# A hybrid decoder layer on eight cores: two more ring slots, later masks, held first loads

### What does this kernel compute?

```python
h = rmsnorm(x, pre_norm_g)                       # x: 512 tokens x 1024
(q_a, k_cmp, v_cmp, k_slc, v_slc, k_win, v_win, gate_a, z_a,
 q_b, k_b, v_b, z_b) = split(h @ w_in)           # 1024 x 3864
qa = rope(q_a)                                   # 8 heads of 64, 2 key/value groups
kc = compress(rope(k_cmp) + pos, w1, w2)         # silu MLP on blocks of 32, stride 16
vc = compress(v_cmp + pos, w1, w2)
o_cmp = softmax(qa @ kc, finished blocks) @ vc   # 31 compressed tokens
o_slc = softmax(qa @ rope(k_slc), chosen blocks) @ v_slc   # 16 wanted, only 8 exist: all
o_win = softmax(qa @ rope(k_win), window 512) @ v_win
o_a = g[0] * o_cmp + g[1] * o_slc + g[2] * o_win # g = sigmoid(gate_a)
o_b = dilated_mixture(rope(q_b), rope(k_b), v_b) # three bands, mixed by denominators
mixed = concat(o_a * silu(z_a), o_b * silu(z_b))
out = x + rmsnorm(mixed @ w_out, post_norm_g)
```

### Which lines change?

The ring gets two more slots in the part of `sq` that is free after the sum of squares; tiles 20 and 21 are the first in them, and from tile 22 on a load waits for tile k-14. The late constants are issued after tile 25, not after tile 20. In period 9 VectorE does masks 2 and 3 before the compressed scores' chain, and ScalarE their exponentials before that chain's. SyncE waits for x of chunk 0 before it issues anything behind the first three loads. The warm-up has 8 products, not 10. Replacements of `raw[:, k % RAW, ...]` by `raw_tile(k)` in the readers are left out below.

```diff
-RAW, WB = 12, 3
+RAW, LATE_RAW, WB = 12, 2, 3
+LATE_FROM = 20
+
+def slot(k):
+    if k < LATE_FROM:
+        return k % RAW
+    return RAW + k - LATE_FROM if k < LATE_FROM + LATE_RAW else slot(k - RAW - LATE_RAW)
+
+def previous(k):
+    if k < LATE_FROM:
+        return k - RAW
+    return None if k < LATE_FROM + LATE_RAW else k - RAW - LATE_RAW
+
+def fills(k):
+    return sum(slot(j) == slot(k) for j in range(k + 1))
...
-WARM_UP = 10
+WARM_UP = 8
...
+        _, late_raw = overlay(("used", NC + (NC + 4) * S), ("late_raw", LATE_RAW * WIDE))
...
-            eng.wait_ge(w_load[k % RAW], 16 * (k // RAW + 1))
+            eng.wait_ge(w_load[slot(k)], 16 * fills(k))
+
+        def raw_tile(k):
+
+            if slot(k) < RAW:
+                return raw[:, slot(k), :]
+            return late_raw[:, WIDE * (slot(k) - RAW):WIDE * (slot(k) - RAW + 1)]
...
             def load_weights(k):
-                if k >= RAW:
-                    free(sp, k - RAW)
+                if k in (LATE_FROM, LATE_FROM + 1):
+                    sp.wait_ge(sq_summed, 1)
+                elif k >= RAW:
+                    free(sp, previous(k))
...
                 sp.dma_start(raw[:, k, 0:KEYS], w_narrow[k][:, 0:KEYS]).then_inc(first_load[k], 16)
+            sp.wait_ge(x_load[0], 16)
             load_x(1)
...
-                if k == 20:
+                if k == 25:
                     sp.dma_start(cst[:, C_EARLY:C_END], consts[:, C_EARLY:C_END]).then_inc(m_load, 16)
...
+                    exps(2)
+                    exps(3)
                     act.wait_ge(cs_shift, 1)
                     A.activation(cs[:, :, :, :], cs[:, :, :, :], ACT.Exp, scale=SCALE).then_inc(cs_exp, 1)
-                    exps(2)
-                    exps(3)
...
                     norm(0)
+                    mask(2)
+                    mask(3)
                     dve.wait_ge(cs_mm, 1)
...
                         .then_inc(cs_shift, 1)
-                    mask(2)
-                    mask(3)
                     norm(1)
```

More of the change, by code:

```diff
@@ L184, in hymba_kernel @@
         x_load = [sem(f"x_load{i}") for i in range(len(X_PIECES))]
-        w_load = [sem(f"w_load{i}") for i in range(RAW)]
+        w_load = [sem(f"w_load{i}") for i in range(RAW + LATE_RAW)]
         p_load, c_load, m_load, small_load = (sem(n) for n in ("p_load", "c_load", "m_load", "small_load"))
@@ L277, in load_weights @@
                 c = columns(k)
-                sp.dma_start(raw[:, k % RAW, c], src[:, c]).then_inc(w_load[k % RAW], 16)
+                sp.dma_start(raw_tile(k)[:, c], src[:, c]).then_inc(w_load[slot(k)], 16)
             def load_x(i):
@@ L342, in split_high @@
                 c = columns(k)
-                A.activation(r32(w_h[:, p % WB, c]), raw[:, k % RAW, c], ACT.Copy).then_inc(w_hi, 1)
+                A.activation(r32(w_h[:, p % WB, c]), raw_tile(k)[:, c], ACT.Copy).then_inc(w_hi, 1)
             def read_aux(name, dst, scale):
@@ L528, in split_low @@
                 c = columns(k)
-                V.tensor_tensor(r32(w_l[:, p % WB, c]), raw[:, k % RAW, c], w_h[:, p % WB, c], ALU.subtract)\
+                V.tensor_tensor(r32(w_l[:, p % WB, c]), raw_tile(k)[:, c], w_h[:, p % WB, c], ALU.subtract)\
                     .then_inc(w_lo, 1)
@@ L828, in aux @@
                 loaded(pe, k)
-                w = raw[:, k % RAW, :]
+                w = raw_tile(k)
                 bank = AUX_BANK[kind]
@@ L859, in project_out @@
                     for half in range(2):
-                        w = raw[:, TILES.index(("wo", o)) % RAW, 512 * half + cols.start:512 * half + cols.stop]
+                        w = raw_tile(TILES.index(("wo", o)))[:, 512 * half + cols.start:512 * half + cols.stop]
                         last = half_out(half, m_sum[:, o, :], w, ps[:, bank, 0:256], o == 0, o == 7)
```

### What did one profiled run look like?

How to read it: one execution, slowest core, us unless ns; L and a number is a source line. 1 busy time by engine, 2 the same in 40 slices (tenths; PEclk the granted TensorE clock), 3 DMA queues, 4 the chain that set the end, 5 groups by cost and what they waited for, 6 DMA issues and landing times.

```text
span 135.2 us, 2267 instructions; the slowest of 8 cores (133.5 to 135.2 us)
## 1 busy us (share of the span) xinstructions
PE 128.0 (95%) x888; PEld 101.6 (75%) x888; DVE 67.0 (50%) x178; ACT 63.3 (47%) x124; POOL 0.8 (1%) x10
## 2 busy tenths in 40 slices
PE   6999999999999999969999899999999999999980
PEld 6889899999996776638677487686788657886850
DVE  0456695996162274050388658227916509440123
ACT  4356767784094641153062567437547238406030
POOL 2000000000000000000000000000000000000000
PEclk9999999999999999999999999999999999999998
DMA  4999998999992999999999995590640000003102
GB/s 88 201 300 310 282 355 308 326 345 324 323 324 87 220 250 316 333 320 326 345 353 338 347 336 235 70 372 30 136 175 0 5 0 0 2 0 95 65 0 78
DMA packets 9818, 28.13 MB, mean 208 GB/s; under 512 B 1488, under 2 KB 2768, under 8 KB 9808
## 3 DMA queue, kind: packets, MB, share of 16 engines
q1 hardware_dynamic: 9808, 27.99, 65.0%
HBM read 27.72 MB, written 0.26 MB: 207 GB/s over the span
## 4 chain that ended last, share of the span: by engine, by line
PE 75%; DMA 14%; DVE 4%; SPq 2%; ACT 2%; issue 1%; DVEq 0%
PE ps L782 16%; PE ps L784 15%; PE ps L783 15%; PE ps L824 13%; DMA raw<-in_w_wide 8%; DMA raw<-in_w_narrow 6%; PE ps L922 3%; PE ps L908 3%; PE ps L878 3%; DVE w_l L529 2%; ACT w_h L343 1%; SPq L284 1%; PE ps L889 1%; PE ps L912 1%; PE ps L932 1%; PE ps L945 1%
## 5 line engine op out<-in xcount | busy, mean ns | idle before, releaser
L782 PE MATMUL ps<-w_h,x_h 128*128 128x384 f32 (+1 forms) x104 | 39.5, 380 | 1.7 <-DVE w_l L529 1.7
L784 PE MATMUL ps<-w_l,x_h 128*128 128x384 f32 (+1 forms) x104 | 37.7, 363 | 0.0
L783 PE MATMUL ps<-w_h,x_l 128*128 128x384 f32 (+1 forms) x104 | 37.7, 363 | 0.0
L529 DVE TENSOR_TENSOR w_l<-raw,w_h 128x1024 fp32r<-128x1024 f32 (+2 forms) x16 | 16.6, 1040 | 16.8 <-ACT w_h L343 16.8
L782 PEld LDWEIGHTS ps<-w_h,x_h 128*128 128x128 f32 x104 | 19.7, 189 | 6.3 <-DVE w_l L529 2.8
L784 PEld LDWEIGHTS ps<-w_l,x_h 128*128 128x128 f32 x104 | 19.7, 189 | 2.0
L783 PEld LDWEIGHTS ps<-w_h,x_l 128*128 128x128 f32 x104 | 19.7, 190 | 1.4
L343 ACT ACTIVATE w_h<-raw 128x1024 fp32r<-128x1024 f32 (+2 forms) x16 | 14.5, 908 | 9.3 <-DMA raw<-in_w_wide 6.0
L824 PE MATMUL ps<-raw,xs 128*64 128x256 f32 x128 | 14.9, 383 | 0.0
L824 PEld LDWEIGHTS ps<-raw,xs 128*64 128x64 f32 x128 | 8.8, 137 | 4.5 <-issue 0.6
L360 ACT ACTIVATE pt<-ps 128x512 f32<-128x512 f32 x8 | 4.8, 595 | 7.5 <-PE ps L908 7.5
(11 more groups left out here) (173 smaller groups left out, 147.6 us busy)
## 6 DMA issues: line engine op xcount, KB each, us to landing
raw<-in_w_wide SPq DMA_DIRECT2D x40, 512.0 KB, 12.5
raw<-in_w_narrow SPq DMA_DIRECT2D x6, 384.0 KB, 10.1
xin<-in_x_pairs SPq DMA_DIRECT2D x2, 512.0 KB, 10.4
raw<-in_w_narrow SPq DMA_DIRECT2D x4, 192.0 KB, 5.4
xin<-in_x_singles SPq DMA_DIRECT2D x3, 256.0 KB, 6.6
cst<-in_consts SPq DMA_DIRECT2D x1, 480.0 KB, 8.3
xin<-in_x_first SPq DMA_DIRECT2D x1, 260.0 KB, 3.6
gpost<-in_post_g SPq DMA_DIRECT2D x2, 128.0 KB, 3.0
```

The lines of the kernel that those rows point to most:

```text
L529: V.tensor_tensor(r32(w_l[:, p % WB, c]), raw[:, k % RAW, c], w_h[:, p % WB, c], ALU.subtract)\
L782: T.matmul(dst, r32(lh), r32(rh_), start=first, stop=False)
L783: T.matmul(dst, r32(ll), r32(rh_), start=False, stop=False)
L784: return T.matmul(dst, r32(lh), r32(rl), start=False, stop=last)
```

### What were the times without the change?

| what | value |
|---|---|
| median of 3 runs | 137.11 us |
| profiled execution: its time, its span on the slowest core | 137.07 us, 135.2 us |
| spans of the 8 cores | 133.5 to 135.2 us |
| TensorE (PE) busy | 128.0 us, 95% |
| VectorE, ScalarE busy | 67.0 us, 63.3 us |
| moved by DMA | 28.13 MB, mean 208 GB/s |
| wide weight tile | 512 KB, 12.5 us from issue to landing (median of 40) |
| late part of the constants (masks) | 480 KB, 8.3 us to landing |
| granted TensorE clock, 8 cores | 0.991 to 0.998 |
| TensorE's idle time for w_l; for masked scores | 1.7 us in 3 waits; 0.4 us in 1 |

### What did the forecast say?

TensorE, 95% busy, was taken to bound the kernel; 137.1 - 1.17 (kb panel wait) - 0.37 (mask wait) - 0.2 (start) = 135.4 us, range 134.3 to 136.7 us.

### Did it help?

Slower: a run takes 12.6% more time than it did.

| | us | slowest core, profiled |
|---|---|---|
| kernel before, 4 executions | 137.43 (136.98 to 138.0) | 135.2 us, clock 0.996 |
| changed kernel, 4 executions | 154.84 (154.67 to 155.5) | 152.8 us, clock 0.823 |

The ratio is 1.1261 (95% interval 1.1199 to 1.1323). It can't be read as a comparison of alike executions: in each of the four of the changed kernel some cores ran with a reduced TensorE clock, in the four of before none did (its profile has 0.991 to 0.998 on all eight cores; for its other executions the times of 137 to 138 us are the evidence).

The account below looks back on a forecast made before the run.

Parts of the forecast that it names:

- the whole sum: All savings taken from the time before: 137.1 - 1.17 - 0.37 - 0.2 = 135.4 us.
- strongest way to slower: Whole load stream slips by the 2.2 us issue delay, the gap at 14.58 grows by that: 137.8 us; slower 0.05.
- Ring slots and masks: More load slots, later mask loads and an earlier second mask: -1.17 at kb panel 0, -0.37 at the third score product.
- hole in the transfers from 40 to 45 us: DMA at 130 GB/s because the ring was full; two slots fill it with 1 MB, panel some 4 us earlier.
- waits of 1.17 and 0.37 us: TensorE's waits for kb panel 0's split and, at the third score product, for the second mask; both claimed to vanish.
- The start: Held loads and eight warm-up rounds before the first products: -0.2 us, between -0.8 and +0.8.
- the lead that the load stream loses: Loads issued at about 4.2 instead of 2.11 us cost the stream behind perhaps 0.2 MB of its lead.
- lack of company: At the start, the first three loads land a little earlier because the others are held back; no separate size.
- The shorter warm-up: Eight rounds end near 4.3 us, no longer in the way of the first product at 5.22.

### Why was the prediction wrong?

**The outcome.** The forecast was 135.4 us, from 134.3 to 136.7; measured were 154.84 us. The main cause is a fall of TensorE's granted clock from 1.00 to 0.81 on one or more pairs of cores, between 9.2 and 10.0 us after the start in the profiled execution, that lasts to the end. The same execution shows its price: four cores at full clock took 133.9 to 135.0 us, the four others 152.3 to 152.8, and the time is that of the slowest. TensorE was 96% busy, so what its products lost went straight into the time: split products of 384 columns started every 0.197 us instead of every 0.173 (14% more), and 48 float32 products read straight from the ring took 6.53 us instead of 5.40 (21% more).
**The step that failed** is the unspoken one under the whole sum: that every core keeps the full clock that all eight showed in the profile before (0.991 to 0.998). The prediction took each saved microsecond at that clock and held no case with another. Its strongest way to slower was a stream of loads that slips by 2.2 us, 137.8 us; that slip did happen in part (below), but at full clock it is worth 0.6 us and has no share in the 17.

**Is the fall the work of the change?** Not alone. On one chip the unchanged kernel before had it in 6 of 7 executions and took 154.46 us, and ring and masks alone, the hold taken out alone, and the start put into the kernel before alone all took 154.6 to 155.1 there. On a second chip the changed kernel took 136.88 us and before 138.04, on a third 137.03 and 138.64. The hold of the loads goes with a higher rate (70 of 176 pairs of cores with it, 36 of 244 without, more in each of four sessions), so part of the first outcome may be the change's. Of the 70, 36 are from one kernel, with the hold and the old ten warm-up products, which fell in all of its 14 executions. For the changed kernel itself the evidence beyond the first comparison (9 of 16 pairs against 0 of 16) is thin: 8 of 76 against 4 of 112. So why the first comparison had the fall in four of four executions and none before stays open. What about a held start could bring the fall nearer wasn't found either: the fall came before, within and without waits of TensorE.

**Ring slots and masks: right in mechanism, and in size within the interval.** The prediction said that the hole in the transfers from 40 to 45 us would fill, that the kb panel would come early enough for ScalarE to go from the zb read straight to its split, and that the waits of 1.17 and 0.37 us would vanish. With the clock full, the stretch moved 350 GB/s instead of 130, the split followed the read, and both waits are gone. These parts with the old start took 136.26 us against 138.04, ratio 0.9861, -1.8 us (interval -1.2 to -2.7) where -1.54 was forecast. One reading was off without effect: the stretch right behind the hole, 45 to 50 us, moved 240 GB/s and not some 325. The 1.17 us are those of the slowest core; three of the eight cores had no such wait before (their cores took 133.5 to 133.8 us), so the gain is that all cores come to 133.6 to 134.2 us, and the mean over cores fell by less, from 135.08 to 133.94.

**The start: the wrong sign.** The term was -0.2 us, in a range of -0.8 to +0.8. Measured at full clock it is +0.6: 136.88 with the held start and eight warm-up products against 136.26 with the old one. The step that failed here is the lead that the load stream loses, put at 0.2 MB and thought to be paid for by an earlier first product. The first loads don't land earlier for lack of company (x of chunk 0 at 4.36 against 4.33 on the slowest cores, at 3.54 to 4.36 against 3.39 to 4.33 over all eight), the next are issued 2.25 us later, and TensorE of the slowest core waits 1.15 and 0.67 us for weights near 11 and 16 us where it had waited 0.19 and 0.29; seven cores wait near 15 us, where two had. The shorter warm-up did what was said, the first product came up to 0.9 us earlier on cores whose data were there, but not on the slowest (5.29 against 5.22); its eight rounds end at 4.84 us in the profile, not near 4.3. It is the hold that costs: with it taken out and eight products kept, 136.45 us against 136.99 on another chip, executions at full clock alone. So at full clock the whole change is worth -1.2 us on one chip and -1.4 on the other, not -1.7.

### What carries over to other kernels?

Look at the spans and granted clocks of all cores before looking for a reason in the diff: cores of one execution that do the same work in 134 and 153 us name the cause, and no wait does. A kernel that keeps TensorE of all cores 95% busy can lose a fifth of the clock in some executions and not in others, as this one did; compare it on more than one chip, with many executions beside the kernel before, and compare executions at equal clock. Here the first load gained nothing from having the others held back, and the stages behind it waited: try such a hold with the waits of all cores beside it.

### What did the runs show of the hardware?

- The fall to 0.81 takes two neighbouring cores together, and came between 9.2 and 14.0 us after the start in all six profiles that have one: 9.2 to 10.0 us in the changed kernel's, 10 to 10.4 in that with the start alone changed, between 9.8 and 14 with the hold and ten warm-up products. Some executions have means of 0.85 to 0.89 on a pair, so there it came later or was shorter.
- Its frequency differed widely for one and the same kernel: the kernel before had it in 0 of 4, 6 of 7, 0 of 11 and 3 of 17 executions of the four sessions. Whether that is the chip or the moment isn't shown, as no chip was knowingly used twice. Among the kernels, the one with held loads and ten warm-up products had it in 6 of 6 and 8 of 8.
- A clock of 0.81 made this kernel 14% longer (152.6 against 134.1 us, the means of the spans in the first comparison), less than the 23% of the clock alone: 1/0.81 = 1.23. Up to 9.2 us the clock was full, and even behind that products lost less than the clock did: split ones of 384 columns are spaced 0.197 against 0.173 us, 14% more, and only the float32 ones straight from the ring, 6.53 against 5.40 us for 48, came near, 21% more. At full clock 384 columns in 0.173 us are 2.22 columns per ns, below 2.4; at 0.81 they are about 1.95, close to one per cycle at 1.94 GHz. By this estimate something besides the clock spaced the split products at full clock; what, wasn't looked into.
